# Another order of work in the attention stage of a hybrid decoder block on eight cores

## The diff under test

On TensorE, the first half of cx1's halo stands ahead of chunk cc1 and the second in its middle, where the first stood; a wait for halo_u goes with it. On ScalarE, a small Exp on a tile of one column stands behind the copy of group 0's scores, the exponentials of group 0 stand behind the copy of group 1's scores, and one half of a weight split moves behind the leave of cc1. On VectorE the merge of the scores is taken out of `softmax_start` as `merge_scores`, and the merges of groups 1 and 2 stand earlier; both halves of cx1 are split ahead of the softmax of group 0. At the end of the stage the high parts of the attention result (a_hi) are written right behind the tanh of ga1 and ahead of the split of chunk co1, and the low parts (a_lo) behind one half-chunk split (co0) in place of three.

```diff
--- before.py
+++ after.py
@@ -167,7 +167,7 @@
         take_cur = sb("take_cur", [P, GROUP, P], U8)
         rope_a, rope_b = (pt_cur[1][:, i, :].rearrange("p (h r) -> p h r", r=ROT) for i in range(2))
         eps, first_mean = sb("eps", [P, 1]), sb("first_mean", [P, 1])
-        ones = sb("ones", [P, 1])
+        ones, warm_exp = sb("ones", [P, 1]), sb("warm_exp", [P, 1])
         ssq = sb("ssq", [P, 5])
         rms = sb("rms", [P, 5])
         rstd = sb("rstd", [P, 5])
@@ -592,13 +592,14 @@
             turn_queries(0)
             pe.wait_ge(q_read, 1)
 
+            pe.wait_ge(halo_u, 1)
+            halo_half("cx1", 0)
+
             def score_and_halo():
                 score(0)
-                pe.wait_ge(halo_u, 1)
-                halo_half("cx1", 0)
+                halo_half("cx1", 1)
 
             own_k8("cc1", between=score_and_halo)
-            halo_half("cx1", 1)
             turn_queries(1)
             score(1)
             pe.wait_ge(q_read, 2)
@@ -843,15 +844,15 @@
             split_high(AT["q0"] + AHEAD, 0, 4)
             turned_queries(0)
             split_high(AT["q0"] + AHEAD, 4)
+            softmax_start(0)
+            nc.scalar.activation(warm_exp[:], eps[:], ACT.Exp)
             split_high(AT["q1"] + AHEAD, 0, 4)
-            softmax_start(0)
-            split_high(AT["q1"] + AHEAD, 4)
-            softmax_exp(0)
-
             act.wait_ge(chunk_done, AT["cc1"] + 1)
             copy(u[:, cols(1)], proj("cc1"), cc_read, rstd[:, 0:1])
             turned_queries(1)
+            split_high(AT["q1"] + AHEAD, 4)
             softmax_start(1)
+            softmax_exp(0)
             leave_halo(1)
             split_high(AT["cc1"] + AHEAD)
             softmax_exp(1)
@@ -890,6 +891,10 @@
                     for t in range(2):
                         act.wait_ge(y_ready, t + 1)
                         copy(tiles(b_hi, t), tiles(y, t), split_hi)
+                else:
+                    for t in range(2):
+                        act.wait_ge(pv_done, 2 * t + 2)
+                        copy(tiles(a_hi, t), attn_t(t), split_hi)
                 split_high(AT[f"ga{half}"] + AHEAD)
 
             def split_turned(dst, name):
@@ -897,10 +902,6 @@
                 act.wait_ge(turned, TURN[name])
                 copy(dst, turn_ps[(TURN[name] - 1) % 2][:, 0:dst.shape[1], :], split_hi)
 
-            act.wait_ge(chunk_done, AT["ga1"] + 1)
-            for half in range(2):
-                act.wait_ge(pv_done, 2 * half + 2)
-                copy(tiles(a_hi, half), attn_t(half), split_hi)
             split_high(AT["co0"] + AHEAD)
             split_high(AT["ao0"] + AHEAD)
 
@@ -1087,11 +1088,13 @@
                 V.tensor_copy(u_t[:, 4 * half:4 * half + 4, 0:HALO_TOKENS],
                               halo_ps.rearrange("p (k t) -> p k t", t=HALO_TOKENS)).then_inc(halo_u, 1)
 
+            def merge_scores(g):
+                dve.wait_ge(prev_copied, g + 1)
+                V.copy_predicated(scores[g % 2][:], take_cur[:], by_group(wide_ps[:])[:, :, 1, :]).then_inc(scores_merged, 1)
+
             def softmax_start(g):
                 h = head_cols(g)
                 s = scores[g % 2]
-                dve.wait_ge(prev_copied, g + 1)
-                V.copy_predicated(s[:], take_cur[:], by_group(wide_ps[:])[:, :, 1, :]).then_inc(scores_merged, 1)
                 dve.wait_ge(scores_merged, g + 1)
                 V.tensor_reduce(row_max[:, h], s[:], AX.X, ALU.max).then_inc(max_ready, 1)
                 dve.wait_ge(max_ready, g + 1)
@@ -1137,19 +1140,22 @@
             gate_u(0)
             split_low(AT["q1"], 4, 8)
             leave_halo_u(0)
+            split_low(AT["cc1"], 0, 4)
             dve.wait_ge(masks_loaded, 16)
             V.tensor_copy(take_cur[:], take_f.unsqueeze(1).to_broadcast([P, GROUP, P])).then_inc(mask_ready, 1)
-            split_low(AT["cc1"], 0, 4)
             split_low(AT["cc1"], 4, 8)
             split_low(AT["cx1"], 0, 4)
+            split_low(AT["cx1"], 4, 8)
             dve.wait_ge(mask_ready, 1)
+            merge_scores(0)
             softmax_start(0)
-            split_low(AT["cx1"], 4, 8)
             split_low(AT["cb0"], 0, 4)
+            merge_scores(1)
+            softmax_start(1)
             softmax_end(0)
 
-            softmax_start(1)
             split_after("cc1")
+            merge_scores(2)
             gate_halo(1)
             softmax_end(1)
             gate_u(1)
@@ -1159,6 +1165,7 @@
             split_low(AT["gc0"], 0, 4)
             softmax_end(2)
 
+            merge_scores(3)
             softmax_start(3)
             leave_halo_u(1)
             split_low(AT["gc0"], 4, 8)
@@ -1181,10 +1188,11 @@
             split_after("gc1")
             for half in range(2):
                 low(tiles(b_lo, half), tiles(y, half), tiles(b_hi, half), f"y{half}")
-            split_after("ga0")
-            split_low(AT["ao0"], 4, 8)
+            split_low(AT["co0"], 4, 8)
             for half in range(2):
                 low(tiles(a_lo, half), attn_t(half), tiles(a_hi, half), f"attn{half}")
+            split_low(AT["ao0"], 0, 4)
+            split_low(AT["ao0"], 4, 8)
             split_low(AT["co1"], 0, 4)
 
             def gate_conv(half):
```

## The program it belongs to

```python
def reference(x, ...):                       # x: 1 x 1024 tokens x 1024, float32
    h = rms_norm(x, g_mix)
    cb, cc, cx, q, k, v, gate_c, gate_a = split(h @ w_in)
    conv_out = (cb * causal_depthwise_conv(cc * cx, conv_w)) @ w_conv_out      # 3 taps
    q, k = partial_rotary(q), partial_rotary(k)     # 16 heads, 4 kv heads, head size 64
    attn = sliding_window_sink_attention(q, k, v, sinks)                       # window 128
    merged = sigmoid(gate_c) * conv_out + sigmoid(gate_a) * (attn @ w_attn_out)
    x = x + merged @ w_o
    h = rms_norm(x, g_ffn)
    gate, up = split(h @ w_gate_up)                 # width 2816
    x = x + (silu(gate) * up) @ w_down
    return rms_norm(x, g_final)
```

## The kernel as it stood

| | before |
|---|---|
| device time, median of 3 runs | 250.91 us (250.52 to 251.75) |
| span of the profiled execution, slowest core | 249.2 us (all cores 247.6 to 249.2) |
| TensorE matmuls (PE) busy | 238.9 us, 96% |
| VectorE (DVE) busy | 212.4 us, 85% |
| ScalarE (ACT) busy | 185.6 us, 74% |
| HBM read | 76.28 MB, 308 GB/s over the span |
| chain that ended last | PE 69%, DMA 12%, DVE 8%, ACT 6% |

### One profiled run, no edit

How to read it: one execution, slowest core, us unless ns; L and a number is a source line. 1 busy time by engine, 2 the same in 40 slices (tenths; PEclk the granted TensorE clock), 3 DMA queues, 4 the chain that set the end, 5 groups by cost and what they waited for, 6 DMA issues and landing times.

```text
span 249.2 us, 3445 instructions; the slowest of 8 cores (247.6 to 249.2 us)
## 1 busy us (share of the span) xinstructions
PE 238.9 (96%) x1320; PEld 191.0 (77%) x1320; DVE 212.4 (85%) x202; ACT 185.6 (74%) x200; POOL 7.5 (3%) x22
## 2 busy tenths in 40 slices
PE   7999999999989999999899999999999999999990
PEld 6888878777776778778688877888888888888780
DVE  3598499565999999999999979999999869679773
ACT  4778697765999999678756665997776676578913
POOL 0000300330000000000000000000000000000000
PEclk9999999999999999999999999999999999999997
DMA  6999999999999999999999999999999999999502
GB/s 138 292 345 312 327 330 330 348 316 346 322 320 335 329 338 329 338 329 341 339 323 347 334 330 323 331 339 334 334 334 338 341 335 330 341 325 340 194 1 84
DMA packets 12975, 77.02 MB, mean 309 GB/s; under 512 B 1568, under 2 KB 1824, under 8 KB 4256
## 3 DMA queue, kind: packets, MB, share of 16 engines
q1 hardware_dynamic: 12672, 76.48, 92.5%
q10 hardware_dynamic: 288, 0.34, 0.4%
HBM read 76.28 MB, written 0.52 MB: 308 GB/s over the span
## 4 chain that ended last, share of the span: by engine, by line
PE 69%; DMA 12%; DVE 8%; ACT 6%; issue 4%; SPq 0%; DVEq 0%; ACTq 0%
PE proj_ps L373 29%; DMA w_raw<-in_w_stream 12%; PE sum_ps L393 11%; PE wide_ps L373 11%; PE wide_ps L393 4%; DVE w_lo L982 4%; PE turn_ps L431 3%; PE sum_ps L445 3%; ACT w_hi L716 3%; PE sum_ps L480 1%; PE sum_ps L477 1%; PE sum_ps L482 1%; PE sum_ps L560 1%; PE wide_ps L461 1%; DVE scores L1094 1%
## 5 line engine op out<-in xcount | busy, mean ns | idle before, releaser
L982 DVE TENSOR_TENSOR w_lo<-w_raw,w_hi 128x2048 fp32r<-128x2048 f32 (+2 forms) x74 | 156.5, 2147 | 14.1 <-ACT w_hi L716 9.7
L716 ACT ACTIVATE w_hi<-w_raw 128x2048 fp32r<-128x2048 f32 (+1 forms) x72 | 130.0, 1847 | 25.2 <-DMA w_raw<-in_w_stream 20.1
L373 PE MATMUL proj_ps<-w_hi,a_hi 128*128 128x512 f32 x160 | 45.0, 403 | 0.0
L373 PE MATMUL proj_ps<-w_hi,a_lo 128*128 128x512 f32 x160 | 43.2, 392 | 1.2 <-DVE a_lo L994 1.2
L373 PE MATMUL proj_ps<-w_lo,a_hi 128*128 128x512 f32 x160 | 43.1, 391 | 0.0
L373 PEld LDWEIGHTS proj_ps<-w_hi,a_lo 128*128 128x128 f32 x160 | 29.9, 188 | 8.3 <-DVE a_lo L994 1.8
L373 PEld LDWEIGHTS proj_ps<-w_lo,a_hi 128*128 128x128 f32 x160 | 29.9, 188 | 6.9 <-DVE w_lo L982 0.6
L373 PEld LDWEIGHTS proj_ps<-w_hi,a_hi 128*128 128x128 f32 x160 | 28.6, 188 | 6.7 <-issue 1.3
L393 PE MATMUL sum_ps<-w_hi,b_hi 128*128 128x512 f32 x44 | 17.2, 391 | 0.0
L393 PE MATMUL sum_ps<-w_hi,b_lo 128*128 128x512 f32 x44 | 17.1, 389 | 0.0
L393 PE MATMUL sum_ps<-w_lo,b_hi 128*128 128x512 f32 x44 | 12.2, 389 | 0.0
(11 more groups left out here) (165 smaller groups left out, 272.8 us busy)
## 6 DMA issues: line engine op xcount, KB each, us to landing
w_raw<-in_w_stream SPq DMA_DIRECT2D x68, 1024.0 KB, 21.1
w_raw<-in_w_stream SPq DMA_DIRECT2D x12, 256.0 KB, 8.1
h_f<-in_xt_own SPq DMA_DIRECT2D x2, 256.0 KB, 4.1
hp_f<-in_xt_prev SPq DMA_DIRECT2D x2, 256.0 KB, 7.6
u_t<-in_g_final SPq DMA_DIRECT2D x1, 512.0 KB, 22.6
out_tokens<-x SPq DMA_DIRECT2D x1, 256.0 KB, 2.2
out_tokens<-x ACTq DMA_DIRECT2D x1, 256.0 KB, 2.7
masks<-in_masks SPq DMA_DIRECT2D x1, 128.0 KB, 31.1
```

Source lines behind the costliest of these rows:

```text
L373: last = nc.tensor.matmul(out, st[:, k, :], weights[meets_low][:, cols(k)], start=(k == 0 and j == 0), stop=(k == KT - 1 and j == len(pass ...
L716: nc.scalar.activation(w_hi[i % HI_SLOTS][:, part], w_raw[i % RAW_SLOTS][:, part], ACT.Copy).then_inc(w_hi_ready, step)
L982: V.tensor_tensor(lo, raw, hi.bitcast(F32), ALU.subtract).then_inc(w_lo_ready, end - first)
```

## Expected

TensorE was taken to bound the stages the change touches; 2.6 us of removed waits, less 0.5 returning at the merged half and 0.2 for the DMA queue, gave 1.9 us: 249.1 us, range 248.1 to 250.5.

## Measured

Change in run time: -0.36%.

The changed kernel takes 249.75 us (median of 22 runs, 248.49 to 251.65) where the kernel before takes 250.67 us in its 22 runs (250.03 to 252.33, and one of 282.74): ratio 0.9964, with a 95% interval of 0.9948 to 0.9979. That is 0.36% faster, about half of the gain that was forecast (250.9 to 249.1). The two distributions differ in form. The shortest execution fell by 1.54 us (250.03 to 248.49), the median by 0.92 us. Of the 22 executions of the changed kernel 13 stand above 249.5 us.

A forecast was written before the change was run, and what follows sets the result against it.

The forecast's parts named there:

- the allowance for the DMA queue: Near the end: the weight queue, busy until about 234 us, leaves about 2 us, so only 0.2 us is taken off.
- the score waits: Attention stage: TensorE's two waits for VectorE's merge before the scores of groups 1 to 3, 1.4 us (0.9 and 0.5), both go.
- the table load: ScalarE, group 0's softmax: the 1.28 us load and group 1's copy go ahead of the exponentials, into idle time; copy ends near 64.7.
- the ceiling of 2.6 us: Attention stage: the most the change can gain, 1.4 us of score waits plus 1.2 us of wait for a_lo.
- VectorE's give-back: VectorE, busy without gaps from 70 to 139 us: 0.3 to 0.8 us returns as TensorE's wait for the merged half.
- the a_lo wait: First attention projection: TensorE's 1.2 us wait goes, as VectorE makes one split of 2.2 us, not three, ahead of a_lo.
- The strongest way to the other side: At cx1's halo and merge 0: 1 us lost at each, gain behind hidden by the DMA queue, 252.0 us; slower 0.06.

## Review

### Why the prediction was right in direction and about twice too large

**What the change did.** TensorE waited in three places of the attention stage, for the score merges of VectorE (two waits, 1.4 us on the slowest core) and for the low part of the attention result (a_lo, 1.2 us). The forecast was that all three would go, and the time with them from 250.9 to 249.1 us. The waits did go, on all eight cores of the profiled execution, with TensorE's work unchanged (238.9 and 238.8 us). Group 1's scores are merged 2.75 us before TensorE wants the tile, and a_lo is ready 3.2 us before its use. On a core whose weights came in time, the last turn of the feed-forward part began 2.49 us earlier (231.91 to 229.42), and the span fell by 2.5 us (249.2 to 246.7). The time fell by half of what was forecast, 0.92 us or 0.36%: a change within 0.5%, to which the prediction had given a chance of 0.28.

**The main cause of the measured outcome.** The time is that of the slowest of eight cores, and there most of the gain was lost again to late weights. In the profiled execution of the changed kernel six cores ended at 245.6 to 247.0 us, and two at 248.2. On one of these the second half of a late chunk (d3) landed at 226.2 us. ScalarE idled 1.30 us for it, VectorE 0.84 us, and act_pair, the product of the last feed-forward pair, which stands behind that split in VectorE's order but does not need it, made TensorE wait 1.23 us; this core gained only 0.73 us at the last turn. Another 0.5 us of it was gone at 52 us already, ahead of all that the change moves; on the other late core that early part was 1.2 us, behind half chunks for which ScalarE had idled, and the wait for act_pair 0.5 us. The second half of d3 landed at 226.2 and 226.3 us on these two cores, and at 225.0 or before on the six that did not wait. The time of the 22 executions is always 1.75 to 1.87 us above the longest span, so one such core sets it. The typical core is not slower: in the 22 executions of the changed kernel the median of all 176 spans is 246.5 us. On another chip it is 246.4 us, and there the median of the longest spans is 246.95 us in place of 247.95. The shortest execution fell by 1.54 us, the median only by 0.92 us.

**How far this is shown.** With a copy of 1 MB more on the weight queue from the middle of the kernel on, d3's second half lands at 228.9 us in the kernel before and at 229.0 in the changed one, and they end at 251.25 and 251.0 us (medians of the cores with a granted clock above 0.97), 0.25 us apart instead of 1.2. Late weights do take the change's worth away. With act_pair put ahead of the late split as well, it is 250.25 us; the means differ by 0.4 us only, so what VectorE's order alone hands on is not settled in size. Less to load decides nothing: with 7/16 of a 2 MB chunk not loaded but set to zero, the changed kernel took 248.66 us and the kernel before gained nothing (ratio 1.0005), but the changed kernel with all its loads took 248.75 us on another chip, where d3's second half landed by 223.3 us on every core and none waited for act_pair. There the change was worth 1.4 us (ratio 0.9955, 0.9929 to 0.9980). Not shown is that each of the 13 executions above 249.5 us had this cause: one of them is traced. Why some cores get their weights later in some executions stays open.

**The step that failed: the allowance for the DMA queue.** The prediction said that the queue, busy until about 234 us, leaves about 2 us, and took off 0.2 us. That was the end of the queue, with no allowance for the spread between cores, and the trace of the kernel before already showed less. On two of its three slowest cores, 3 and 7, d3's second half landed at 227.1 us, ScalarE had idled for it, and TensorE waited 0.6 us for act_pair. Core 3, ScalarE's timeline and TensorE's wait:

```profile
227.25 1.92 ACT L716 ACTIVATE w_hi<-w_raw 128x2048 fp32r<-128x2048 f32 x1 [0.71 <-DMA w_raw<-in_w_stream]
...
PE turn_ps L431 <- DVE act_pair L1266: 0.6, 1, 0.6
```

So nothing was left there to move into, not 2 us, had the weights landed at the same times again. In the profiled execution of the changed kernel they landed 2.5 us earlier (224.0 us in place of 226.5, medians of the cores), which is not the change's doing, as far as runs show: with a copy of 1 MB added to the weight queue they landed together in both kernels, at 228.9 and 229.0 us.

On the two late cores 0.1 and 0.7 us of a gain of 2.5 us were left at the last turn, what was lost before 52 us counted in. The Trainium skill, "HBM Reference", section "Specifications (TRN2)", says that two cores share the bandwidth of one HBM domain and gives about 358 GB/s to each. The trace agrees in order of size: 327 to 346 GB/s on each core in stretches of 40 us between 20 and 220 us, at a DMA busy share of 0.99 to 1.01. That a pair's sharing makes a given core late is shown by no run here.

**A term that was good for that core only: the score waits.** 1.4 us was the sum on the slowest core. Over the eight cores of that execution the waits were 0.3 to 1.4 us (mean 1.0), and 0 to 1.2 us (mean 0.4) in an execution of the kernel before with a lighter weight stream, which is the same up to there. They followed the landing of one half chunk (cb0's second), behind which stood the table load and the copy that the merge needs. So the worth of this part is itself a matter of when weights land, and the ceiling of 2.6 us was that of a core with late ones. The whole change is worth 1.2 us on the median core on another chip; the 2.05 us between the two profiled executions are in part the luck of a later stream in the one before.

**VectorE's give-back was smaller.** The prediction expected 0.3 to 0.8 us to return at the turn of the merged halves. It was 0.2 us. Done alone, the order around a_lo gave back 0.3 us there (ratio 0.9979). The score part alone had a ratio of 0.9982 and shortened the a_lo wait from 1.2 to 0.5 us, since it puts VectorE further ahead. So part of the a_lo wait goes with either part of the change: alone they shorten the median span by 0.5 and 0.9 us, together by 1.2.

**The table load.** It takes 1.28 us and moved from 63.8 us, on the path of the scores, to 58.3 us (core 2 in both kernels), where ScalarE had idled for a load. The Trainium skill, "ScalarE: Activation LUTs", section "What ACT_TABLE_LOAD costs", measures 1283 ns for it; the trace agrees, 1.28 us in both kernels.

**The strongest way to the other side did not come.** With the halo of cx1 (the projection of the two tokens ahead of the core's own) put ahead of chunk cc1, a core could have had to wait for cx1's arrival. None of the eight cores waited at this place, and the merge of group 0's scores, behind both halves of cx1, started at 60.89 us in place of 60.81 (core 2). The halo waits of 0.5 and 0.3 us on the two late cores stand at another halo, that of cc1, whose order the change leaves alone.

### What to carry to other kernels

Where the metric is the slowest of several cores that all stream at full rate, read the slack of the stream on every core and in more than one execution, and count a gain only up to it: here 2.5 us of removed waits on a core with punctual weights became 0.9 us of time. A wait that a fixed order hands on can be taken out: put what needs no new data ahead of an instruction that waits for a load. Waits one behind the other on the same helper engine overlap, so two removals are to be measured alone and together before their sum is believed.

### What the hardware showed that was not expected

The same kernel before took 250.64 (without the execution of 282.74 us), 249.81, 250.19 and 250.23 us (medians) on different occasions and chips, a difference of 0.8 us, nearly as large as the effect. Its spread reaches 2.3 us, almost all of it from one or two cores that end late.

From VectorE's last instruction to the end of the span 3.1 to 4.0 us pass, with the same store of the output: 3.16 us on core 5 and 3.42 us on core 2 of one execution of the changed kernel, 4.01 us on core 4 of another.

A copy of 1 MB from DRAM to DRAM on the weight queue put off the weights behind it by about 6 us, where half a chunk, also 1 MB but from DRAM to SBUF, takes 3.1 us of that queue.
